# A hybrid attention step on one core: logits units and stage edges reordered, new sample keys moved by DMA

## The diff under test

- Query projection: the indexer units of the last group are spread over one step fewer.
- Prompt attention (p and r): in the map jobs the logits of jobs g+2 and g+3 are both issued inside the application of job g, one unit (a half) per group of transposes; before, those of g+3 were issued whole at the unapplied job and around the applied one. In the head jobs the units stand where they stood.
- Prompt attention, start: the first pair of query heads, the first keys and the part of the distance table that the first tile uses are loaded first; lambda is computed after the first two jobs.
- Sample attention: the 16 new keys of each stream are put behind the cached ones by a DMA from SBUF to SBUF on SyncE's queue, not by a copy on GpSimd. The plan of the selection is the same.
- Feed-forward: the first two loads of attention outputs are issued by ScalarE, not GpSimd, and split first; the last group's results are stored by SyncE.

```diff
@@ project_queries
-        return mine[len(mine) * max(bi - 1, 0) // (QBLK - 1):len(mine) * bi // (QBLK - 1)]
+        steps = QBLK - 1 if gi < NGR - 1 else QBLK - 2
+        return mine[len(mine) * max(bi - 1, 0) // steps:len(mine) * min(bi, steps) // steps]
@@ attend_prompt, SyncE
-            queries(QA, 0, 0, H_A, s_qa)
-            keys(0)
-            for dst, src in ((DT[:, :], dist), (idn[:, :], ident), (lam4, lambdas), (gB[:, :], sub_g)):
+            first, rest = (slice(0, 1), slice(1, ABLK))
+            for part, done in ((first, s_q0), (rest, s_qa[0])):
+                for copy in range(2):
+                    sp.dma_start(QA[0][copy * DH:(copy + 1) * DH, :, :, :].bitcast(F32)
+                                 .rearrange("d (h b) u q -> d h b (u q)", h=2)[:, :, part, :],
+                                 qT[T0, :, part, :, :].rearrange("(h d) b u q -> d h b (u q)", h=2)).then_inc(done, 16)
+                if part == first:
+                    keys(0)
+                    sp.dma_start(DT[:, nearest[0]:PKEYS], dist[:, nearest[0]:PKEYS]).then_inc(s_d0, 16)
+            for dst, src in ((idn[:, :], ident), (DT[:, 0:nearest[0]], dist[:, 0:nearest[0]]), (lam4, lambdas),
+                             (gB[:, :], sub_g)):
                 sp.dma_start(dst, src).then_inc(s_c, 16)
@@ attend_prompt, TensorE
-                early = g + AHEAD < NG and groups[t] > 1
+                G = groups[t]
+                ahead = [j for j in ((g + AHEAD,) if m < H_A else (g + AHEAD - 1, g + AHEAD)) if j < NG]
+                units = [(j, k) for j in ahead for k in range(halves[j // JOBS])]
+
+                def logits_between(i):
+                    for u, (j, k) in enumerate(units):
+                        at = u if m > H_A else 0 if u == 0 and G > 1 else G - 1
+                        if i == min(at, G - 1):
+                            logits(j, slice(k, k + 1))
+
                 transposes(0)
-                for k in range(1, groups[t]):
+                for k in range(1, G):
                     transposes(k)
-                    if k == 1 and early:
-                        logits(g + AHEAD, slice(0, 1))
+                    logits_between(k - 1)
                     products(k - 1)
-                if g + AHEAD < NG:
-                    logits(g + AHEAD, slice(1, None) if early else slice(None))
-                products(groups[t] - 1)
+                logits_between(G - 1)
+                products(G - 1)
...
                 if applied(g):
                     apply(g)
-                elif g + AHEAD < NG:
-                    logits(g + AHEAD)
@@ attend_prompt, VectorE (the same for ScalarE's exponential of lambda)
-            dve.wait_ge(s_c, 64)
-            for i in range(2):
-                dve.tensor_tensor_reduce(out=OM[:, i * DH:(i + 1) * DH], in0=lam4[:, 2 * i, :],
...
-            dve.wait_ge(s_lam, 6)
             dve.wait_ge(s_x0, XB)
...
+            dve.wait_ge(s_d0, 16)
             if first_masked == 0:
                 dve.wait_ge(s_m[0], 16)
...
             take(0)
             take(1)
+            dve.wait_ge(s_c, 64)
+            for i in range(2):
+                dve.tensor_tensor_reduce(out=OM[:, i * DH:(i + 1) * DH], in0=lam4[:, 2 * i, :],
...
+            dve.wait_ge(s_lam, 6)
@@ attend_sample
+            def new_keys(b):
+                sp.dma_start(KB[b % 2][:, :, PAST:SKEYS], KN[:, 1:5, b * Q:(b + 1) * Q]).then_inc(s_kb[b % 2], 16)
+
...
                 sp.dma_start(KB[i][:, :, 0:PAST], cache_kb[b]).then_inc(s_kb[i], 16)
+                if b >= 2:
+                    new_keys(b)
...
                 stream(b)
+                if b == 1:
+                    sp.wait_ge(s_kn, 2)
+                    new_keys(0)
+                    new_keys(1)
...
-                pool.tensor_copy(KB[b % 2][:, :, PAST:SKEYS], KN[:, 1:5, b * Q:(b + 1) * Q]).then_inc(s_kb2, 1)
...
-                    pe.wait_ge(s_kb2, b + 1)
+                    pe.wait_ge(s_kb[b % 2], 32 * (b // 2 + 1))
@@ feed_forward
+                else:
+                    for t in range(nt):
+                        sp.wait_ge(s_t5, g * NT1 + t + 1)
+                        sp.dma_start(y[token(g, t):token(g, t) + P, :], Y[:, t, :]).then_inc(s_ye, 16)
+                    sp.wait_ge(s_ye, 16 * nt)
...
-            load_o(0, 0)
-            load_o(0, 1)
...
+            for t in range(2):
+                act.dma_start(TR[t][:, :, :], oT[:, :, token(0, t):token(0, t) + P]).then_inc(s_o0[t], 16)
...
+            o_hi_part(0, 0)
             for j in range(4):
                 w_hi_part(0, 0, j)
-                o_hi_part(0, j)
+                if j < 3:
+                    o_hi_part(0, j + 1)
```

More of the change, by code:

```diff
@@ L1084, in attend_prompt @@
         s_d0 = sem("s_d0")
+        s_q0 = sem("s_q0")
+        s_first = sem("s_first")
         s_x0 = sem("s_x0")
@@ L1222, in _ @@
             pool.wait_ge(s_c, 64)
+            pool.wait_ge(s_d0, 16)
             if first_masked > 0:
@@ L1246, in logits @@
                 t, m = divmod(g, JOBS)
+                if g == 0:
+                    pe.wait_ge(s_q0, 32)
                 if m == 0:
                     pe.wait_ge(s_ka[t], 16)
+                if m == (1 if t == 0 else 0):
                     pe.wait_ge(s_qa[t % QR], QDMA * (t // QR + 1))
@@ L1372, in finish @@
                                    ACT.Copy).then_inc(s_fc, 1)
+            softmax(0)
+            softmax(1)
             act.wait_ge(s_lam, 2)
             act.activation(lv[:, 2:4], lv[:, 0:2], ACT.Exp).then_inc(s_lam, 1)
-            softmax(0)
-            softmax(1)
             for g in range(NG):
@@ L1484, in _ @@
                 dve.scalar_tensor_tensor(DA[0][:, 0:n_of[0]], DA[0][:, 0:n_of[0]], -BIG,
-                                         DT[:, nearest[0]:PKEYS], ALU.mult, ALU.add).then_inc(s_d0, 1)
-                dve.wait_ge(s_d0, 1)
+                                         DT[:, nearest[0]:PKEYS], ALU.mult, ALU.add).then_inc(s_first, 1)
+                dve.wait_ge(s_first, 1)
             take(0)
             take(1)
+            dve.wait_ge(s_c, 64)
+            for i in range(2):
+                dve.tensor_tensor_reduce(out=OM[:, i * DH:(i + 1) * DH], in0=lam4[:, 2 * i, :],
+                                         in1=lam4[:, 2 * i + 1, :], scale=1.0, scalar=0.0,
+                                         op0=ALU.mult, op1=ALU.add, accum_out=lv[:, i:i + 1]).then_inc(s_lam, 1)
+            dve.wait_ge(s_lam, 3)
+            dve.tensor_tensor(lv[:, 4:5], lv[:, 3:4], lv[:, 2:3], ALU.subtract).then_inc(s_lam, 1)
+            dve.wait_ge(s_lam, 4)
+            dve.tensor_scalar(lv[:, 5:6], lv[:, 4:5], -LAM_INIT, None, ALU.add).then_inc(s_lam, 1)
+            dve.tensor_scalar(gB[:, :], gB[:, :], 1.0 - LAM_INIT, None, ALU.mult).then_inc(s_lam, 1)
+            dve.wait_ge(s_lam, 6)
             for g in range(NG):
@@ L1601, in attend_sample @@
         s_kt2 = sem("s_kt2")
-        s_kb2 = sem("s_kb2")
         s_lam = sem("s_lam")
@@ L1734, in _ @@
                 pool.memset(t, 0.0).then_inc(s_z, 1)
[L1735 to L1738, removed]
-                pool.tensor_copy(KB[b % 2][:, :, PAST:SKEYS], KN[:, 1:5, b * Q:(b + 1) * Q]).then_inc(s_kb2, 1)
-            pool.wait_ge(s_kn, 2)
-            keys(0)
-            keys(1)
             hand_overs(pool, range(B))
             for g in range(JOBS):
-                if 2 <= g + 1 < B:
-                    keys(g + 1)
                 hand_overs(pool, range(B + 2 * g, B + 2 * g + 2) if g < B else range(2 * B + g, 2 * B + g + 1))
@@ L2110, in feed_forward @@
         s_o = [sem(f"s_o{i}") for i in range(2)]
+        s_o0 = [sem(f"s_o0{i}") for i in range(2)]
         s_ohi = sem("s_ohi")
@@ L2131, in feed_forward @@
         s_y = sem("s_y")
+        s_ye = sem("s_ye")
         def chain(name, tiles, rows):
@@ L2301, in group @@
                     pool.tensor_tensor(v, v, const[:, 2:3], ALU.pow).then_inc(s_t4, 1)
-                    pool.wait_ge(s_t5, g * NT1 + t + 1)
-                    pool.dma_start(y[token(g, t):token(g, t) + P, :], Y[:, t, :]).then_inc(s_y, 16)
                     if not final:
+                        pool.wait_ge(s_t5, g * NT1 + t + 1)
+                        pool.dma_start(y[token(g, t):token(g, t) + P, :], Y[:, t, :]).then_inc(s_y, 16)
                         load_x(g + 1, t)
             groups(pool, group)
-            pool.wait_ge(s_y, 16 * sum(sizes))
+            pool.wait_ge(s_y, 16 * sum(sizes[:-1]))
             if hosted:
@@ L2424, in o_hi_part @@
                 tok = slice(t * P, t * P + P)
-                act.wait_ge(s_o[t % 2], g * (NT1 * 8) + 16 * (t // 2 + 1))
+                if g == 0 and t < 2:
+                    act.wait_ge(s_o0[t], 16)
+                else:
+                    act.wait_ge(s_o[t % 2], g * (NT1 * 8) + 16 * (t // 2))
                 act.activation(A_hi[:, :, tok], TR[t % 2][:, :, :], ACT.Copy).then_inc(s_ohi, 1)
+            for t in range(2):
```

(9 more changed lines are left out.)

## The program it belongs to

```python
def _dsa_attend(qa, qi, wi, qpos, qchunk, ka, va, ki, kpos, kchunk, k_top):
    rel = jax.nn.relu(jnp.einsum('bqhd,bld->bqhl', qi, ki).astype(f32) * (D_IDX ** -0.5))
    score = jnp.einsum('bqhl,bqh->bql', rel, wi.astype(f32) * (H_I ** -0.5))
    ...
    _, sel = lax.top_k(score, k_top)
    ...
    logits = jnp.einsum('bqhd,bqkd->bqhk', qa, k_sel).astype(f32) * (DH_A ** -0.5)
    logits = logits - _alibi_slopes(H_A)[None, None, :, None] * dist[:, :, None, :]
    logits = jnp.where(valid[:, :, None, :], logits, -jnp.inf)
    p = jax.nn.softmax(logits, axis=-1).astype(va.dtype)
    return jnp.einsum('bqhk,bqkd->bqhd', p, v_sel)

def _diff_attend(qb, qpos, qchunk, kb, vb, kpos, kchunk, lam):
    logits = jnp.einsum('bqhcd,blhcd->bhcql', qb, kb).astype(f32) * (DH_B ** -0.5)
    ...
    p = jax.nn.softmax(logits, axis=-1)
    a = (p[:, :, 0] - lam * p[:, :, 1]).astype(vb.dtype)
    return jnp.einsum('bhql,blhe->bqhe', a, vb)

def _finish(h, o_a, o_b, subln_g, lam_init, w_o, g_mlp, w_up, w_down):
    ...
    h = h + o @ w_o
    u = jax.nn.relu(_rmsnorm(h, g_mlp) @ w_up)
    return h + (u * u) @ w_down
```

## Baseline

| | before |
|---|---|
| time, median of 3 runs | 3878.54 us (3877.07 to 3885.38) |
| the profiled execution: its own time | 3880.51 us |
| the profiled execution: span | 3878.7 us |
| mean granted TensorE clock, share of full speed | 0.956 |
| TensorE (PE) busy | 3504.6 us, 90% |
| VectorE (DVE) busy | 2142.1 us, 55% |
| ScalarE (ACT) busy | 1867.5 us, 48% |
| GpSimd (POOL) busy | 254.8 us, 7% |
| DMA, mean over the span | 108 GB/s |

### One profiled run, no edit

The page is one execution under the profiler, slowest core; times in us unless marked ns, Lnnn a source line. Parts: engine busy times, 40 slices in busy tenths (PEclk is TensorE's granted clock), DMA queues, the critical chain, the costliest instruction groups (busy, mean ns, idle before and its releaser), DMA issues. The chain is left out here.

```text
span 3878.7 us, 49946 instructions
## 1 busy us (share of the span) xinstructions
PE 3504.6 (90%) x19049; PEld 2953.6 (76%) x19049; DVE 2142.1 (55%) x3853; ACT 1867.5 (48%) x2907; POOL 254.8 (7%) x442
## 2 busy tenths in 40 slices
PE   8998997776799689998999699999996999999997
PEld 6886786334588578887888488888885888799996
DVE  4334764887466367777776555555553434443333
ACT  2213443664366367786776255565552333332331
POOL 1000010000010110002000100001001000100000
PEclk9998998887799899999999799999998999999998
DMA  5547445541831322433432441111104323322221
GB/s 156 156 139 233 148 151 186 191 154 25 209 77 43 132 87 87 143 116 120 143 108 96 142 140 36 48 38 42 35 6 142 109 98 109 131 81 72 87 70 45
DMA packets 231295, 419.86 MB, mean 108 GB/s; under 512 B 28832, under 2 KB 129184, under 8 KB 221856
## 3 DMA queue, kind: packets, MB, share of 16 engines
q1 hardware_dynamic: 189808, 333.93, 26.8%
q0 software_dynamic: 17072, 71.68, 5.6%
q10 hardware_dynamic: 24192, 11.24, 1.1%
HBM read 336.69 MB, written 80.12 MB: 107 GB/s over the span
## 5 line engine op out<-in xcount | busy, mean ns | idle before, releaser
L1293 PE MATMUL rPV<-rV,rPTr 128*128 128x64 f32 (+1 forms) x2592 | 337.6, 271 | 0.7 <-ACT rPTr L1361 0.7
L1293 PEld LDWEIGHTS rPV<-rV,rPTr 128*128 128x128 f32 x2592 | 326.2, 191 | 10.8 <-issue 1.1
L2478 ACT ACTIVATE gRU<-gUP 128x512 f32<-128x512 f32 (+1 forms) x64 | 41.8, 653 | 497.7 <-PE gUP L2318 497.7
L1361 ACT ACTIVATE rPTr<-rTP 128x512 f32<-128x512 f32 (+1 forms) x360 | 189.2, 553 | 164.2 <-PE rTP L1282 161.6
L1345 ACT ACTIVATE rX<-rX,rmx 128x1168 f32<-128x1168 f32 (+7 forms) x128 | 210.7, 1646 | 116.2 <-DVE rmx L1423 115.9
L2318 PE MATMUL gUP<-gA_hi,gW_hi 128*128 128x320 f32 (+2 forms) x784 | 222.9, 334 | 7.8 <-DVE gW_lo L2520 6.1
L2318 PE MATMUL gUP<-gA_hi,gW_lo 128*128 128x320 f32 (+2 forms) x784 | 222.6, 334 | 0.0
L2318 PE MATMUL gUP<-gA_lo,gW_hi 128*128 128x320 f32 (+2 forms) x784 | 222.5, 334 | 0.0
L2318 PE MATMUL fUP<-fA_hi,fW_hi 128*128 128x512 f32 (+1 forms) x544 | 208.0, 382 | 15.2 <-DVE fW_lo L2520 11.2
L951 ACT ACTIVATE fajunk<-faS,fav 128x2064 int8<-128x2064 f32 (+4 forms) x120 | 205.6, 1714 | 12.1 <-DMA y<-fY 9.8
L2520 DVE TENSOR_TENSOR fW_lo<-fW_raw,fW_hi 128x2048 fp32r<-128x2048 f32 x72 | 163.4, 2291 | 81.4 <-ACT fW_hi L2420 81.4
(11 more groups left out here) (408 smaller groups left out, 8761.2 us busy)
## 6 DMA issues: line engine op xcount, KB each, us to landing
fW_raw<-w_up SPq DMA_DIRECT2D x32, 1024.0 KB, 5.1
fW_raw<-w_down SPq DMA_DIRECT2D x32, 1024.0 KB, 5.0
gW_raw<-w_up SPq DMA_DIRECT2D x32, 1024.0 KB, 5.0
gW_raw<-w_down SPq DMA_DIRECT2D x32, 1024.0 KB, 4.9
qT<-qOUT SPq DMA_DIRECT2D x40, 512.0 KB, 3.3
sKB<-cache_kb SPq DMA_DIRECT2D x8, 2048.0 KB, 13.5
sVB<-cache_vb SPq DMA_DIRECT2D x8, 2048.0 KB, 8.1
kT<-ktz ACTq DMA_DIRECT2D x17, 640.0 KB, 4.1
```

Source lines behind the costliest of these rows:

```text
L1293: mm = pe.matmul(pv[:, 0:size], PTr[n % 3][:, j - 4 * k, :], V[:, j, a:a + size], start=(j == 0), stop=(j == blk[t] - 1))
L1361: act.activation(PTr[n % 3][:, 0:size, :], TP[bank_use[("p", n)] % 2][:, 0:size, :], ACT.Copy).then_inc(s_pt, 1)
L2478: act.activation(RU[:, 0:nt * P].rearrange("p (n w) -> p n w", n=n), UP[f % 2][:, 0:n, 0:width], ACT.Relu).then_inc(s_ru, 1)
```

## Measured

Slower: a run takes 3.3% more time than it did.

The changed kernel took 4009.77 us (median of 4 runs, 4003.73 to 4013.23), the kernel before 3880.65 us (median of 4, 3877.07 to 3885.38). The ratio is 1.033, 95% interval 1.0312 to 1.0348. The profiled execution spans 4007.2 us against 3878.7 us.

What follows compares the result with a forecast made beforehand. TensorE was taken to set the pace, busy nearly throughout late prompt attention and both feed-forward stages, so only its waits could be won. 8 + 4 + 8 + 18 - 8 = 30 us won gave 3849 us, range 3828 to 3872.

Steps and rivals of the forecast that it cites:

- Map heads, late stage: Late prompt attention: spreading logits units over one apply's groups removes most of 34.4 us of waits for VectorE; 18 us won.
- Map heads, early stage: Early prompt attention: transposes wait on the combined X, where heads are short and 7.5 us already go that way; 8 us lost.
- The strongest way to slower: Both attentions: 64 map pairs wait about 1 us each, each new-key DMA delays the sample stream 2 us; 3890 us, slower 0.07.
- Starts of the attention stages: First logits of late and early prompt attention: needed columns loaded earlier, lambda put off; 8 us won late, 4 early.
- Starts of the feed-forward stages: Both feed-forward stage starts: load of transposed outputs issued first from ScalarE's queue; perhaps 2 us won from each.
- Final stores: Ends of the feed-forward stages: last results stored by SyncE; 1 us won each.
- Sample attention: New keys in sample attention: a DMA behind the 2 MB load is no quicker; between 3 us lost and 3 won, so 0.
- Last units of the query stage: End of the query projection: its last units end one step sooner; 2 us won.

## Looking back

### Why the prediction was wrong

I forecast 3849 us, a gain of 30; it became 4009.77 us, a loss of 129.

**The main cause.** The new order of the map logits costs all of the loss. With it undone and the rest of the change kept, the kernel took 3869.39 us, ratio 0.9959; with it alone on the old kernel 4031.07 us, ratio 1.0376. Before, TensorE issued the logits of job g+3 whole at an unapplied job, between two applications. The change moved them into the next application, one unit per group. With this one move undone, and the logits of the applied jobs still spread one unit per group, the time was 3869.70 us. So it is the move, not the spreading: the logits of a pair's second map came later, and with them all that needs them.

**How the move costs time in the late prompt attention (+94.0 us).** In ScalarE's program order the exponential of a later job stands ahead of copies that TensorE needs for its products, and in the trace they ran in that order. Since its logits now come later, ScalarE stood idle 4.17 us ahead of one such exponential and then ran it for 1.59 us, while the transposes were done at 2559.3 us and their copies began at 2562.2; TensorE idled 2.36 us. The wait of products for copies rose from 0.7 to 96.4 us. With the exponentials issued behind the copies and nothing else changed, this wait fell to 0.2 us and the stage by 81.3 us. The Trainium skill, page "TensorE: Matmul & The Clock Gate", section "Architectural detail: the array is 16× 32×32, not 1× 128×128", says that ScalarE's queue is strictly first in, first out; the trace agrees: the copies, whose inputs were ready, ran only behind the exponential.

**In the early prompt attention (+40.4 us)** only the last of the eight tiles has copies behind such an exponential in the same job, and the wait of products for copies was 11.9 us before and after. There the wait of transposes for the combined weights rose from 7.5 to 41.3 us; with the logits put back it was 7.3 us, and with the exponentials moved behind the copies in the late stage and in the last early tile it was 43.9. That this is the chain of logits, maximum, exponential and combination of the pair's second map, no longer covered by other work, is read from these waits and was not tried alone.

**The clock took its share.** After the 2.36 us of idle time above, the granted clock was 0.50 for the next 2.01 us, the 1.2 GHz level, as these rows of the changed kernel show (stretch, then busy us and count of each engine, PEclk, DMA):

```profile
2560.53:2562.89 2.36, 0.00 (x0) 0.03 (x1) 1.42 (x5) 2.31 (x4) 0.00 (x0) 1.00 0.01 3
2562.89:2564.90 2.01, 2.01 (x9) 2.01 (x10) 0.00 (x0) 0.34 (x1) 0.00 (x0) 0.50 0.00 0
```

The same page of the Trainium skill, section "What's actually happening", says that a hardware monitor sets the share of clock pulses by how busy the engine has been recently. The trace agrees in so far as the half-rate stretch began with the first matmul behind a wait. In the late stage the same matmuls were busy 690.3 us against 662.2 before and 661.1 to 667.9 in the kernels with the old order of map logits, so some 22 to 29 us of the 94.0 are the clock. In the early stage it was 307.6 us against 296.2 before, but kernels with the old order had 295.0 to 304.2, so its share there is not settled.

Point by point, the terms of the sum:

- *Map heads, late stage: 18 us won.* This is the step that failed, wrong in sign: 94.0 us lost. The waits of logits for VectorE did shrink, 34.4 to 2.6 us, as I expected. But I counted them as a gain without asking what TensorE's early logits were covering. The prediction named the shorter lead and saw only the transposes' wait on the combined weights (8.0 us here); it never walked ScalarE's order of issue, where the 96.4 us arose.
- *Map heads, early stage: 8 us lost.* The right wait, mis-sized: it grew by 33.8 us and the stage by 40.4.
- *The strongest way to slower: 1 us for each of 64 pairs of maps and 2 us for each new-key DMA, 3890 us, chance 0.07.* The way was the right one as to the lead, and its price per pair, a guess, was about right in the early stage: 1.1 us over 32 pairs (374.9 less 338.8 us with the order put back). In the late stage it was 3.0 us over 32 pairs (808.4 less 713.4); in the pair looked at, 2.03 of 4.64 us were the clock, which was left out. The DMAs held nothing up: the sample attention was 7.3 us shorter. The figure was also added up wrong: 64 and 16 us lost less 38 won give about 3920 us, not 3890.
- *Starts of the attention stages: 8 and 4 us won.* About right for the late stage: with the order of map logits alone put back, from the first matmul to the first product of values took 22.6 us, before 30.1 us, 7.5 us less. In the early stage it was 14.9 against 16.6 us, 1.7 us less, under half of the 4. In the totals of the stages not all of it shows: in that kernel's trace the late stage was 1.0 us shorter and the early one 4.3 us longer, with a granted clock of 0.91 against 0.94. Two other kernels with the same early stage took 333.0 and 332.0 us for it at 0.94, so that much is spread between executions.
- *Starts of the feed-forward stages: 2 us won each.* Wrong in sign: +9.1 and +11.1 us. The load on ScalarE's queue was used 16.4 us after its issue. With the old order of map logits and GpSimd issuing the load again, the starts were 6.1 and 7.2 us shorter than with ScalarE issuing it, and the kernel took 3848.61 us. The other 3.4 and 3.3 us over the kernel before stay open.
- *Final stores: 1 us won each.* Too small: 7.2 and 9.0 us. Before, GpSimd issued each store after a wait for VectorE and only then took the next tile's inverse root; a tile cost 3.4 us in a row. With SyncE storing, VectorE scales the first three tiles in 3.67 us. No run puts the stores back alone, but the six kernels with the new stores all show these two stretches at 16.4 to 16.5 and 14.3 to 14.4 us, the two without at 23.6 to 23.7 and 23.4.
- *Sample attention: nothing.* It was 7.3 us shorter. I looked at the copy (0.24 us) and at the load in front of it. That fits the first of TensorE's two waits (9.7 us), whose load landed some 2 us ahead of the copy. I missed that GpSimd did its copies only after waits for finished mask rows: ahead of the second wait (6.3 us) the load had landed at about 808.1 us, and the copy came at 817.73, as the rows below this list show. With the DMA the first wait was 8.1 us and the second was gone. With the copies by GpSimd again they were 16.3 us, and the stage took 319.0 us against 310.1.
- *Last units of the query stage: 2 us.* Not settled: the next stage's first logits came at 654.5 us in the changed kernel and at 649.9 to 653.2 in five others with the new spreading, against 652.9 and 656.0 in the two without it.

The copy of new keys by GpSimd for which TensorE stood idle 6.3 us (timeline of the kernel before):

```profile
816.66 0.55 POOL L1003 DMA_DIRECT2D masks<-sHD  x1 [30.98 <-DVE sHD L864]
...
817.73 0.25 POOL L1739 COPY sKB<-sKN 128x64 f32<-128x64 f32 x1
```

Without the new order the rest of the change came to 13.6 us won by medians (3883.02 less 3869.39), against 20 us in my sum (8 + 4 + 8); without ScalarE's loads as well to 37.4 us won (3886.0 less 3848.61).

### What to carry to other kernels

Before work of a pipeline is issued later to remove a wait, ask what it covers where it stands, and walk the issue order of every engine in between: an instruction that has to wait can hold up those behind it on its engine, though their inputs are ready, as an exponential did the copies on ScalarE and a wait for a mask row the key copies on GpSimd. The large loss here and the gain in the sample attention are the same thing; so, as far as the traces show, are the final stores taken out of GpSimd's queue. Price a new wait of TensorE at more than its length, for the matmuls behind it may run at half clock: in one pair of maps 2.61 us of idle time brought 2.03 us more, and over the late stage 65.9 us (118.7 less 52.8) brought 28.2.

### What the runs showed of the hardware that was not expected

- A gap of 2.36 us was followed by a stretch at a granted clock of 0.50, though TensorE had been busy 4.18 of the 4.23 us ahead of it (and 8.22 of the 11.30 us ahead of those). The clock was still 1.00 during the gap itself.
- A load of 512 KB, issued by ScalarE within 0.02 us of SyncE's first weight load, was used 16.4 us later; by GpSimd, 0.64 us after it, 8.7 us later. In a kernel that differs from the latter by the issuer alone it was 16.6 us. With the issuer goes the order in which this load and the others enter; which of the two does it was not tried apart.
